# The last four output units of the second attention as seven products of quarters

### What does this kernel compute?

```
def hybrid_layer(x, ...):
    h = rms_norm(x, norm1_g)
    proj = h @ w_in
    z, xbc, dt_raw, q, k, v, g_ssd, g_att = jnp.split(proj, IN_SPLITS, axis=-1)
    y_ssd = ssd_branch(z, xbc, dt_raw, ...) @ w_ssd_out
    y_att = swa_sink_branch(q, k, v, positions, ...) @ w_attn_out
    merged = jax.nn.sigmoid(g_ssd) * y_ssd + jax.nn.sigmoid(g_att) * y_att
    x = x + merged @ w_out
    h2 = rms_norm(x, norm2_g).reshape(b * s, d)
    y_moe = hier_moe(h2, ...)
    return x + y_moe.reshape(b, s, d)
```

### What does the change do?

The four units of `w_attn_out2` in groups 6 and 7 are done by `seven` under the name "swo", with these additions:

- The attention's output is taken as quarters (`swo_in`); the four mixes, the sums and the kept part lie in `spare`, 4096 columns of SBUF behind `work`.
- VectorE makes the mixes in group 5, ahead of that group's `uppers` and `joined`. In groups 6 and 7 it does `uppers` and `joined` of the two units ahead of y. `gated_swa` reads the bank of "b" and frees it, as it freed the one bank of a unit before.
- GpSimd makes the sums of the four units between those of the fourth and the fifth gate unit.
- ScalarE copies "one" of each unit in groups 6 and 7.
- Two early loads of experts' weights go to `spare`. They move from the start of the z units to the last output unit of the SSD.

```diff
--- before.py
+++ after.py
@@ -459,8 +459,17 @@
             w = ring[u % RING].rearrange("p (k n) -> p k n", k=KD)
             return {"A11": w[:, 0:KH, 0:P], "A12": w[:, KH:KD, 0:P], "A21": w[:, 0:KH, P:2 * P], "A22": w[:, KH:KD, P:2 * P]}
 
+        SEVEN_SWO = list(range(4))
+        swo_in = {f"B{k + 1}{t + 1}": qkv_tok[:, k, 0:4 * SEQ].rearrange("p (k t) -> p k t", k=4)[:, :, t * P:(t + 1) * P]
+                  for k in range(2) for t in range(TT)}
+        swo_mix = [block4(spare[:, 512 * n:512 * n + 512]) for n in range(4)]
+        swo_sums = [[block4(spare[:, SLOT + 512 * n:SLOT + 512 * n + 512]) for n in range(3)]]
+        swo_kept = [spare[:, SLOT + 1536:SLOT + 2048].rearrange("p (a n) -> p a n", a=4)]
+
         def x_blocks(a):
 
+            if isinstance(a, dict):
+                return a
             return {"B11": a[:, 0:KH, 0:P], "B12": a[:, 0:KH, P:SEQ], "B21": a[:, KH:KD, 0:P], "B22": a[:, KH:KD, P:SEQ]}
 
         first_ssd = UNITS.index(("w_ssd_out2", 0, 2048))
@@ -1223,8 +1232,8 @@
                     if n == 6:
                         for h in range(A_HEADS // 2):
                             pe.wait_ge(bank_free("swa_o", h), used("swa_o", h))
-                    to_features(("o_swa", 2 * n - 12), "w_attn_out2", osw)
-                    to_features(("o_swa", 2 * n - 11), "w_attn_out2", osw)
+                    for i in (2 * n - 12, 2 * n - 11):
+                        seven("swo", "w_attn_out2", SEVEN_SWO, i, swo_in, swo_mix, swo_sums)
 
             pe.wait_ge(S("xbc_ready"), 1)
             chunk_products(0)
@@ -1600,6 +1609,8 @@
             for u, (name, i, n) in enumerate(UNITS):
                 if u in (first_ssd + 4, first_ssd + 5, first_ssd + 6):
                     early_experts(2 + 2 * (u - first_ssd - 4), 4 + 2 * (u - first_ssd - 4))
+                if u == first_ssd + 7:
+                    early_experts(0, 2)
                 if 0 <= u - RING - first_down < 16:
                     p, b = divmod(u - RING - first_down, 4)
                     if b == 0:
@@ -1620,8 +1631,6 @@
                                  row_buf[0:PROB, :].rearrange("p (r i) -> p r i", r=2)).then_inc(S("rows_out"), 16)
                 if u == UNITS.index(("w_o_mla", 0, 2048)) + RING:
                     invert_blocks()
-                if u == UNITS.index(("w_z2", 0, 2048)):
-                    early_experts(0, 2)
                 first = half if u == 0 else 0
                 sp.dma_start(ring[u % RING][:, first:n], A[name][i][:, first:n]).then_inc(landed[u % RING], 16)
                 if u == 0:
@@ -1759,7 +1768,9 @@
                     down_sums(p, n)
             weight_sums("att2", "w_att2", SEVEN_ATT2, att_sums)
             pool.wait_ge(product_ready, made("xt", 0, 3))
-            weight_sums("gates2", "w_gates2", SEVEN_GATES2, gates2_sums)
+            weight_sums("gates2", "w_gates2", SEVEN_GATES2, gates2_sums, 0, 4)
+            weight_sums("swo", "w_attn_out2", SEVEN_SWO, swo_sums)
+            weight_sums("gates2", "w_gates2", SEVEN_GATES2, gates2_sums, 4, 8)
 
             def ssd_sums(p, n):
 
@@ -2248,6 +2259,9 @@
                 elif n < 6:
                     gate_kept2(2 * n - 4)
                     gate_kept2(2 * n - 3)
+                else:
+                    kept("swo", SEVEN_SWO, 2 * n - 12, swo_kept)
+                    kept("swo", SEVEN_SWO, 2 * n - 11, swo_kept)
                 if n == 5:
                     for i in range(4, 8):
                         act.wait_ge(bank_free("gates2", i, "b"), used("gates2", i, "b"))
@@ -2986,10 +3000,9 @@
 
             def gated_swa(i):
                 pair = slice(2 * i, 2 * i + 2)
-                dve.wait_ge(product_ready, made("o_swa", i))
                 if i == 0:
                     dve.wait_ge(S("att_gate_ready"), 1)
-                mul(gA[:, pair, :], gA[:, pair, :], quads(at(("o_swa", i))[:, :], 2)).then_inc(bank_free("o_swa", i), 1)
+                mul(gA[:, pair, :], gA[:, pair, :], quads(at("swo", i, "b")[:, :], 2)).then_inc(bank_free("swo", i, "b"), 1)
 
             def mask_rows(n):
                 dve.wait_ge(S(f"rows_landed{n % 4}"), 16 * (n // 4 + 1))
@@ -3044,6 +3057,15 @@
                 if n == 3:
                     dve.wait_ge(product_ready, made("z", 7))
                     last_mixes("gates2", hT, gates2_mix)
+                if n == 5:
+                    for h in range(A_HEADS // 2):
+                        dve.wait_ge(bank_free("swa_o", h), used("swa_o", h))
+                    first_mixes("swo", swo_in, swo_mix)
+                    last_mixes("swo", swo_in, swo_mix)
+                if n >= 6:
+                    for i in (2 * n - 12, 2 * n - 11):
+                        uppers("swo", SEVEN_SWO, i, swo_kept)
+                        joined("swo", SEVEN_SWO, i, swo_kept)
                 if n in (4, 5):
                     for g_ in (2 * n - 8, 2 * n - 7):
                         uppers("gates2", SEVEN_GATES2, g_, gates2_kept)
```

### Where does the old version spend its time?

One profiled execution on the slowest core, in us unless ns is written; L12 is line 12 of the kernel. 1 busy time (PEld: TensorE's weight loads), 2 busy tenths in 40 slices (PEclk: granted clock), 3 DMA queues, 4 the chain that ended last, 5 costly groups with the idle time before them and its releaser, 6 DMA issues.

```text
span 1425.7 us, 27250 instructions
## 1 busy us (share of the span) xinstructions
PE 1365.8 (96%) x11358; PEld 1150.1 (81%) x11358; DVE 681.0 (48%) x1587; ACT 326.1 (23%) x734; POOL 401.6 (28%) x318
## 2 busy tenths in 40 slices
PE   9999999999999999999999999999999997888768
PEld 8978999998899999998888999998666664554435
DVE  3838675341588886668844664544211110111100
ACT  1153311330111111122555630102111111111101
POOL 1516651530287887330001233830000000000000
PEclk9999999999999999999999999999999999999989
DMA  8443524224444446444433444667999999999996
GB/s 344 152 170 133 190 95 165 90 103 160 151 161 165 150 141 213 148 167 159 177 118 134 147 164 177 262 247 312 429 429 430 431 432 429 431 430 430 430 428 275
DMA packets 46281, 349.37 MB, mean 245 GB/s; under 512 B 11112, under 2 KB 12232, under 8 KB 20432
## 3 DMA queue, kind: packets, MB, share of 16 engines
q1 hardware_dynamic: 42848, 339.12, 60.4%
q10 hardware_dynamic: 2960, 6.40, 1.3%
q0 software_dynamic: 352, 2.11, 0.4%
HBM read 396.43 MB, written 1.51 MB: 279 GB/s over the span
## 4 chain that ended last, share of the span: by engine, by line
PE 81%; DMA 12%; DVE 3%; issue 2%; ACT 1%; POOL 1%; SPq 0%; DVEq 0%; ACTq 0%; POOLq 0%
PE bank L632 21%; PE bank L553 15%; DMA ring<-w_up_e_dram 11%; PE bank L1456 7%; PE bank L1092 4%; PE bank L567 4%; PE bank L1478 3%; PE bank L1503 3%; PE bank L1290 3%; PE bank L1489 3%; PE bank L680 2%; PE bank L819 1%; PE bank L775 1%; PE bank L620 1%; PE bank L1255 1%
## 5 line engine op out<-in xcount | busy, mean ns | idle before, releaser
L2358 DVE TENSOR_TENSOR row_sb<-scratch,bank 128x256 f32<-128x256 f32 x20 | 8.4, 421 | 317.5 <-PE bank L1456 317.5
L553 PE MATMUL bank<-work,ring 128*128 128x256 f32 x704 | 153.6, 379 | 0.0
L553 PEld LDWEIGHTS bank<-work,ring 128*128 128x128 f32 x704 | 133.4, 190 | 18.8 <-issue 1.0
L1689 POOL TENSOR_TENSOR work<-ring 128x512 f32<-128x512 f32 x45 | 58.3, 1296 | 243.7 <-PE bank L632 102.5
L632 PE MATMUL bank<-hT,ring 128*128 128x128 f32 x832 | 103.4, 276 | 1.3 <-DVE work L2352 1.2
L632 PEld LDWEIGHTS bank<-hT,ring 128*128 128x128 f32 x832 | 98.0, 192 | 6.5 <-issue 4.4
L1456 PE MATMUL bank<-ring,work 128*32 128x256 f32 x928 | 77.2, 396 | 19.5 <-issue 8.1
L632 PE MATMUL bank<-work 128*128 128x128 f32 x760 | 93.1, 275 | 0.4 <-POOL work L1691 0.4
L1456 PE MATMUL bank<-work 128*32 128x256 f32 x944 | 74.6, 386 | 15.8 <-DMA work<-w_up_e_dram 6.7
L632 PEld LDWEIGHTS bank<-work 128*128 128x128 f32 x760 | 88.9, 192 | 0.5 <-POOL work L1691 0.5
L553 PE MATMUL bank<-hT,ring 128*128 128x256 f32 x384 | 85.0, 380 | 1.3 <-DVE work L2352 1.3
(11 more groups left out here) (454 smaller groups left out, 2784.1 us busy)
## 6 DMA issues: line engine op xcount, KB each, us to landing
work<-w_down_e_dram SPq DMA_DIRECT2D x16, 3072.0 KB, 38.4
work<-w_up_e_dram SPq DMA_DIRECT2D x9, 3072.0 KB, 36.1
work<-w_gate_e_dram SPq DMA_DIRECT2D x8, 3072.0 KB, 37.1
ring<-w_gate_e_dram SPq DMA_DIRECT2D x8, 3072.0 KB, 39.5
ring<-w_up_dram SPq DMA_DIRECT2D x22, 1024.0 KB, 4.8
ring<-w_up_e_dram SPq DMA_DIRECT2D x7, 3072.0 KB, 39.8
ring<-w_gates_dram SPq DMA_DIRECT2D x20, 1024.0 KB, 4.8
ring<-w_qkv_dram SPq DMA_DIRECT2D x12, 1024.0 KB, 4.8
```

The costliest lines, as they stand in the source:

```text
L553: m = mm(b[:, j * SEQ:(j + 1) * SEQ], w[:, k, j * P:(j + 1) * P], tile(k), start=(k == 0), stop=(k == kt - 1))
L1689: nc.gpsimd.tensor_tensor(s[0], w["A21"], w["A22"], ALU.add).then_inc(S(name + "_summed"), 1)
```

### How long did it take before?

| | before |
|---|---|
| median of 3 runs | 1427.58 us (1427.52 to 1429.32) |
| the profiled execution | 1427.48 us, span 1425.7 us |
| busy share | PE 96%, VectorE 48%, GpSimd 28%, ScalarE 23% |
| DMA | 349.37 MB, mean 245 GB/s |
| mean granted clock of TensorE | 0.993 |

### What happened to the run time?

Run time went up by 0.87%.

The changed kernel takes **1440.68 us** (median of 3 runs, 1439.92 to 1441.05), the kernel before 1427.58 (1427.52 to 1429.32). The ratio is 1.0087, with a 95% interval of 1.0073 to 1.01: the change costs 13.1 us. The profiled execution after took 1440.68 with a span of 1439.0 (before 1427.48 and 1425.7).

What follows compares the result with a forecast made beforehand. TensorE's progress was taken as the bound. Stops of 4.2, 1.65, 1.75, 4.1 and 2.0 us less 2.6 saved gave +11.1; with 1.3 for the clock, 1427.48 became 1440 us, range 1431 to 1446.

Steps and rivals of the forecast that it cites:

- The path: TensorE's delay in groups 6 and 7 reaches the end one to one; SSD products and first later experts 11 to 13 us later.
- The mixes: VectorE's four subtractions in group 5 take turns with GpSimd's sums and take 6.8 us instead of 2.8.
- Stop 1: First new unit: TensorE waits for bank 6 (3.2 us), then bank 0 (1.0), behind VectorE's late sums; 4.2 us.
- Stops 2 and 3: Second unit's second product waits for bank 3, freed by `y_turned(4)`, 1.65 us; then `turn_y(5)` waits for `y_norm(5)`, 1.75 us.
- Stops 4 and 5: Third unit's "a" waits for `gated_swa(0)`, 4.1 us; fifth gate unit's "a" waits for `gated_swa(2)`, 2.0 us.
- The clock: One fall of TensorE's clock towards 1.2 GHz behind the about 4 us idle inside the third unit, costing 1.3 us.
- Mixes without turns: Rival: the four subtractions in group 5 take 2.8 us, leaving +7.7 us, 1435 us; chance 0.12.
- Faster: Rival: all TensorE stops together stay under 2.6 us, so the saving arrives; 1424.9 us with none; chance 0.09.
- The clock falls more often: Rival: two clock falls at 2.7 us each, behind the first and third new units' waits; 1444 us; chance 0.13.
- VectorE is never late: Rival: only 1.7 us each remain at the third unit and fifth gate unit; +0.8 us, 1428.3, no change; chance 0.09.

Runs made afterwards that it cites:

- the sums wait: Changed kernel, with GpSimd beginning its sums of the output weights only when VectorE's four mixes are done: 1438.86 us, ratio 1.0067.
- the stops filled: Changed kernel plus products that nothing reads, 14 in the third output unit and 8 in the fifth gate unit, ahead of the bank wait: 1442.43 us.
- both edits: Changed kernel with the mixes in group 2 and gated_swa right behind the joined sums of its unit: 1426.20 us, ratio 0.9993.

### Why the prediction held in its sum, and where its steps missed

**The path.** Right. The chain, the SSD and the first experts all moved by one amount, 14.3 us; the tail gave back 1.0. The forecast had 11 to 13 for that marker: too little.

**The mixes.** Right: 6.77 us for 6.8. With GpSimd idle they take 2.61, and 0.69 each once its sums wait. The Trainium skill (SBUF — State Buffer, section "SBUF: two separate sides") says that VectorE and GpSimd have a pair of ports in common, an exclusive lock held for a whole instruction. The runs agree for VectorE's instructions with two SBUF operands (1.75 us beside GpSimd, 0.69 after it). The one-input `y_norm` waits as well (1.50 us at 830.00 for the 0.48 that it takes alone, at 789.63 in the run with the mixes in group 2).

**Stop 1.** Right in place and cause, 3.69 us for 4.2. The mixes alone give 3.07 of it in the kernel before.

**Stops 2 and 3.** Missed: 1.65 and 1.75 us were counted, and neither occurred. The step that failed is the one that has the second unit's sums begin at 844.4. They began at 847.62, since the clock had fallen behind stop 1 and the first unit's "a" was late itself. y's steps were then through, and `y_norm(5)` ended at 854.55 (853.05 + 1.50), before TensorE's 855.52. The mechanism is real: stop 2 stood there with 1.62 us when the sums wait, and stop 3 with 2.26, 3.31 and 2.25 in three kernels in which the first unit was quicker. Two of them, with the gating moved and with the stops filled, have the changed kernel's instructions up to there. From `yo` of group 5 to the third unit they take 26.4 and 27.1 us (835.45 to 861.83, 835.49 to 862.54) against 23.8 (834.79 to 858.60), so in these executions the longer slow clock behind stop 1 goes with the shorter stage.

**Stops 4 and 5.** Right: 3.71 for 4.1 and 2.12 for 2.0. They go with the gating moved up, not with the mixes moved.

**The clock.** The step that failed by most: one fall at 1.3 us was counted, three came, 6.4 us together. I took stop 4 alone to be long enough. By the Trainium skill (TensorE: Matmul & The Clock Gate, section "HAM oscillation") the work behind each long gap pays, and that both stop 1 and stop 4 would was said and not counted. The trace after agrees for both (6.8 and 3.4 us at 0.50) and goes further: a stop of 2.12 us sufficed.

That the time came out so near is in part luck, because errors met: 3.4 us of stops that were not there and 0.8 too much in stops 1, 4 and 5 against 5.1 too little for the clock, and 1.0 in small pieces against the 1.0 of the tail. The first two are not independent: in the two executions with the shorter fall behind stop 1, stop 3 came. Stop 2 stayed away in these two as well; that the fall kept it away is not shown.

**The rivals.** "Mixes without turns" did not hold, as the mixes took turns. Its 1435 us is near the 1434.53 of the mixes in group 2, but by another sum: it had 10.3 us of stops and no fall, that run 6.4 us of stops and two falls. "Faster" at 1424.9 asked that `gated_swa` be early; that is needed and not enough, as mixes out of GpSimd's way are needed too, and 1.3 of the 2.6 us then still go to smaller waits. "The clock falls more often" came nearest on the clock (three falls at 6.4 us for two at 5.4), with a smaller sum of stops around it. "VectorE is never late" fell with the mixes alone.

The five runs of the changed kernel with an edit came out 1.2 to 4.4 us over what I expected, all to one side. I took away a stop and its fall and let the rest stand. When the sums wait, the next places that need VectorE took part of it over. With the gating moved and with the stops filled it was stop 3, which came ahead of the edit and is a difference between executions, and with the mixes in group 2 a fall outside the change.

What stays open is why the clock falls behind one stop and not behind another (below), and whether the version with both edits is faster than the kernel before: 0.07% is not told from nothing by these runs.

### What carries over to other kernels?

Before work is given to an engine off the critical path, read how long its results lie ready before TensorE asks for them, and who else uses SBUF then: here four subtractions of 0.69 us take 6.77 beside GpSimd and 2.61 at a place where GpSimd is idle. A bank taken over from a tile that is copied out early to one that is freed at the end of a group brings that group's order onto the path; moving the freeing step up was needed here to get back what the change had lost. Price the clock behind every stop, not the longest alone, and don't add up stops as if they were independent.

### What was not expected of the hardware?

The clock fell to the level of 1.2 GHz behind stops of 2.12 us (884.43), 2.13 (sums wait, at 882.0), 2.25 (stops filled, at 857.0) and 2.99 us (with 0.70 close behind it); it stayed at 2.4 GHz behind 1.86 us (879.10, mixes in group 2), behind 3.07 us with the products of 256 columns, and behind 3.95 us in the tail before. The length of the gap alone does not decide it; what else does, these runs don't show.

GpSimd and VectorE take turns and both lose: beside the mixes of the changed kernel GpSimd's sums take up to 1.71 us instead of 1.27, and the one mix that met a sum in the run where the sums wait took 1.75 instead of 0.69; a pair takes some 1.7 us. What reads a bank as one operand is not held: the step of y at 844.63 in the run where the sums wait takes 0.68 us beside a sum of 1.71.
